# One QK matmul over both halves of a differential-attention head, from a block-diagonal Q tile

## The chip, the cores and the metric

One Trainium2 chip, all 8 of its cores, each running the same program on its own data: a core has one of the 4 sequences and every second block of 128 queries of it. Nothing is exchanged between cores. The metric is the device time of the slowest core in microseconds (us).

Engines in the profile: PE is TensorE's matmuls, PEld its weight loads, DVE is VectorE, ACT is ScalarE, POOL is GpSimd and SP is SyncE. PSUM, which PE writes, has 8 banks of 512 fp32 columns on 128 partitions.

## The reference, cut to what matters

A layer of an encoder: 8 heads of differential attention beside a convolution branch, merged by sigmoid gates, then an MLP. Each head has two query/key halves of 64 dimensions (`c` = 0, 1) and one value of 128 dimensions. For a block of 128 queries the two halves give two softmax matrices, and the second is subtracted with a weight `lam`:

```python
s = jnp.einsum('bhcqd,bhckd->bhcqk', qb, kb).astype(jnp.float32) * scale   # c = 0, 1
s = jnp.where(mask, s, neg)                # chunks of 64, causal
p = jax.nn.softmax(s, axis=-1)
a = p[:, :, 0] - lam * p[:, :, 1]
outs.append(jnp.einsum('bhqk,bhkv->bhqv', a.astype(v.dtype), v[:, :, :kend]))
...
att = rms_norm(att, subln_g[l]) * (1.0 - lam_init)
...
g_att * att + g_conv * conv                # gates: sigmoids of a projection
```

## The kernel before, in words

The program runs in stages: tables and the convolution branch (to 629 us), attention with the gate merge (to about 2150 us), then the output projection, two layer norms and the MLP. The change lies in the attention stage alone.

**Order.** No planner is at work. Each engine executes its instructions in the order in which the Python code issues them. `do()` (L87) issues one instruction, `group()` (L94) a run of matmuls with one signal at its end. Both first issue the waits that follow from a list of what is read and written (`Res` objects). `Eng.wait` (L39) leaves a wait out if the engine has already waited for that count; only PE leaves out waits for its own earlier work, so on DVE, ACT and POOL an instruction that writes what the engine itself wrote before waits for that to complete.

**A head.** Per head h a core has 32 blocks of 128 context tokens; the 16 odd ones are its own query blocks ("own"). `proj_block` (L575) makes Q, K and V of one block in PSUM bank 6 (8 matmuls of 384 columns for an own block, 256 otherwise), then DVE copies V to `VX` (L587) and multiplies by cosine (`ra`, L597) and sine (`rb`, L599), and POOL combines them to `qk_tm` (L601, L603). `finish_block` (L605), put off by one to three blocks (`flush_proj`), transposes on PE into bank 7 (L606 for K, L608 for Q), and DVE copies to `KT` (L610) and `QT` (L613). In `QT` partitions 0 to 63 are half 0 and 64 to 127 are half 1. The blocks of head 0 are projected ahead of the loop, those of head h+1 inside head h, two for each query block j.

**Batches.** `make_batches` (L620) cuts the work of query block j into batches of up to 4 key blocks without a mask ("r"), and one last batch of the two newest key blocks with the mask ("s"). Per head there are 64 r batches (56 of 4 slots, 8 of 2) and 16 s batches. A batch takes three steps:
- `qk` (L639, matmuls at L646): for each half c and each slot one matmul with K as stationary operand (64 rows) and Q as moving operand (64 rows, 128 columns). Half c goes to PSUM bank `2*buf + c`; `buf` alternates over the batches, so banks 0 to 3 hold two batches.
- `ex` (L653): ACT computes the exponentials from PSUM to `PT` (L662, one instruction of both banks; 3 buffers) or, for an s batch, to `PTd` in three instructions (L669, L671, L673).
- `pvmm` (L676, matmuls at L682): for each half and slot P times V (129 columns, the last of ones gives the row sums), summed in banks 4 and 5.

In the loop (L755) the order is `ex(b)`, `qk(b+1)`, `pvmm(b)`. After the first batch of a query block come the transpose of a block of the previous head's result (`att_transpose`, L714, with the copy to `attT` on DVE, L717), a `finish_block` and the next projection. After the last batch come `normalize` (L687: a copy on ACT, L692, then five DVE instructions, the last of which, L701, squares into `junk` for the row sum), another `finish_block` and another projection.

**Gate merge.** At the end of head h, `gates_merge(h-1)` (L720) takes four groups of 512 tokens. PE projects two gates to two banks (L727, 2 x 8 matmuls of 512 columns); ACT takes the sigmoids to `sA` and `sC` (L730, L732); DVE multiplies `sA` by `attT` (L734), `sC` by the convolution result `cm` (L736) and adds (L738). `sA` and `sC` exist once. Then `finalize_head` (L705) takes a square root on ACT and 16 scalings on DVE, and the next head begins. After the last head there is one more gate merge.

At the beginning of the stage POOL sets the ones column of `VX` and clears `PTd` (L550, L551), then issues the loads of the first weights (`load_wqkv`, L553).

## Time and profile before

| | |
|---|---|
| time, median of 2 runs | 2970.72 us (2968.97 to 2972.48) |
| the profiled execution: time | 2969.47 us |
| its span (slowest core, number 7) | 2968.3 us; the cores 2927.7 to 2968.3 |
| busy, whole span | PE 2110.8, PEld 1127.4, DVE 1048.1, ACT 1064.5, POOL 343.1 us |
| mean granted clock of PE, by core | 0.895 to 0.908 |

The profile is of one execution, on its slowest core. A share of the span says little here, since the stages have different limits. PE's matmuls are pipelined, so its busy time is not a measure of how full the array is. "Granted clock" 1.0 is 2.4 GHz for PE, 0.5 is 1.2 GHz. Where a row of a timeline has "x8", eight instructions of a kind follow each other, and its time runs from the first start to the last end; in brackets stands how long the engine sat idle before it, and what ended that.

### The profile page before, as it was taken

How to read it: one execution, taken by the hardware profiler on the slowest of the kernel's cores; microseconds unless marked ns; L12 is line 12 of the kernel's file. 1: busy time of each engine (PE TensorE's matmuls, PEld its weight loads, DVE VectorE, ACT ScalarE, POOL GpSimd, SP SyncE). 2: the span in 40 equal slices, each digit the busy share in tenths (PEclk: the TensorE clock that was granted, in tenths of full speed). 3: DMA queues.
4: the chain of work that ended last, by engine and by line, in shares of the span. 5: the costliest groups of instructions: out<-in, count | busy, mean ns of one | idle time of the engine just before them, and what ended most of it. 6: DMA issues, size and time to landing. Idle time of an engine off the chain costs nothing.

```text
span 2968.3 us, 45707 instructions; the slowest of 8 cores (2927.7 to 2968.3 us)
## 1 busy us (share of the span) xinstructions
PE 2110.8 (71%) x16160; PEld 1127.4 (38%) x16160; DVE 1048.1 (35%) x3098; ACT 1064.5 (36%) x1467; POOL 343.1 (12%) x717
## 2 busy tenths in 40 slices
PE   0799996555776777767777777777636868868684
PEld 0344442223454544445444454545312323323232
DVE  3232323513425243353433425331223262442623
ACT  0111112410564645556465564657513112021220
POOL 1000003113112111121111111100000000000000
PEclk9999997868998989999898999986877979979897
DMA  9300001030001010010101000000084848757564
GB/s 135 56 1 1 1 1 28 1 29 8 5 2 12 2 19 1 1 19 2 19 2 18 2 2 8 2 8 1 8 154 59 127 96 123 118 109 122 100 99 85
DMA packets 125662, 117.68 MB, mean 40 GB/s; under 512 B 43904, under 2 KB 119168, under 8 KB 125312
## 3 DMA queue, kind: packets, MB, share of 16 engines
q0 software_dynamic: 119824, 95.43, 23.2%
q1 hardware_dynamic: 5616, 19.33, 1.9%
q8 instruction: 134, 2.20, 0.3%
q14 instruction: 88, 0.72, 0.1%
HBM read 201.78 MB, written 8.39 MB: 71 GB/s over the span
## 4 chain that ended last, share of the span: by engine, by line
PE 49%; ACT 15%; DVE 15%; DMA 10%; issue 9%; DVEq 1%; another core or an unknown queue 1%; POOL 1%; ACTq 0%; SPq 0%; POOLq 0%
PE P L381 8%; PE P L584 7%; DMA W<-w_ff 7%; PE P L938 6%; ACT PT L662 6%; PE P L682 5%; PE P L918 5%; PE P L727 4%; PE P L646 3%; PE P L355 2%; PE P L351 2%; DVE ra L597 2%; ACT PTd L669 2%; ACT PTd L671 2%; PE P L471 2%
## 5 line engine op out<-in xcount | busy, mean ns | idle before, releaser
L662 ACT ACTIVATE PT<-P,cst 128x1024 bf16<-128x1024 f32 (+1 forms) x512 | 529.7, 1059 | 249.4 <-PE P L646 245.9
L584 PE MATMUL P<-wqkv,xT_bf 128*128 128x256 bf16 (+1 forms) x2048 | 355.6, 321 | 76.4 <-DVE KT L610 42.3
L682 PE MATMUL P<-VX,PT 128*128 128x129 bf16 x3840 | 323.9, 227 | 96.7 <-ACT PT L662 91.0
L918 PE MATMUL P<-h1T,W 128*128 128x512 bf16 x1024 | 252.6, 411 | 89.9 <-ACT hr L923 42.3
L682 PEld LDWEIGHTS P<-VX,PT 128*128 128x128 bf16 x3840 | 238.9, 100 | 167.5 <-issue 148.5
L938 PE MATMUL P<-W,hidT 128*128 128x512 bf16 x1024 | 238.3, 396 | 36.9 <-DMA W<-w_ff 28.3
L584 PEld LDWEIGHTS P<-wqkv,xT_bf 128*128 128x128 bf16 x2048 | 196.3, 103 | 169.0 <-issue 112.0
L646 PE MATMUL P<-QT,KT 64*128 64x128 bf16 x4352 | 247.3, 226 | 4.2 <-ACT sC L732 4.2
L381 PE MATMUL P<-ubuf,diag 128*128 128x512 bf16 x992 | 229.3, 394 | 15.7 <-DVE ubuf L370 15.7
L693 DVE RECIPROCAL nst<-Oc 128x2 f32<-128x2 f32 x128 | 21.3, 166 | 567.1 <-ACT Oc L692 567.1
L601 POOL TENSOR_TENSOR qk_tm<-ra,rb 128x64 bf16<-128x64 f32 (+1 forms) x256 | 98.8, 386 | 984.4 <-DVE attT L717 549.6
L918 PEld LDWEIGHTS P<-h1T,W 128*128 128x128 bf16 x1024 | 104.8, 104 | 236.8 <-issue 138.2
L646 PEld LDWEIGHTS P<-QT,KT 64*128 64x128 bf16 x4352 | 132.8, 96 | 116.4 <-issue 75.8
L938 PEld LDWEIGHTS P<-W,hidT 128*128 128x128 bf16 x1024 | 103.0, 101 | 171.1 <-issue 61.3
L923 ACT ACTIVATE hr<-P,cst 128x512 f32<-128x512 f32 x128 | 87.6, 687 | 199.7 <-PE P L918 188.7
L925 DVE TENSOR_TENSOR hidT<-hr 128x512 bf16<-128x512 f32 x128 | 88.4, 692 | 199.5 <-ACT hr L923 199.5
L381 PEld LDWEIGHTS P<-ubuf,diag 128*128 128x128 bf16 x992 | 97.7, 99 | 147.4 <-issue 35.2
L587 DVE CAST VX<-P 128x128 bf16<-128x128 f32 x256 | 74.1, 290 | 194.7 <-PE P L584 149.8
L847 ACT ACTIVATE bmv<-bmv,cst 128x1 f32<-128x1 f32 x32 | 9.4, 295 | 363.0 <-DVE bmv L845 363.0
L606 PE MATMUL P<-ident_b,qk_tm 128*128 128x128 bf16 x256 | 57.2, 223 | 113.3 <-DVE attT L717 83.8
L682 PE MATMUL P<-VX,PTd 128*128 128x129 bf16 x512 | 54.7, 234 | 115.8 <-ACT PTd L673 115.5
L106 POOL DMA_DIRECT2D W<-w_ff x64 | 56.0, 877 | 694.4 <-PE P L918 409.0
(131 smaller groups left out, 2355.5 us busy)
## 6 DMA issues: line engine op xcount, KB each, us to landing
W<-w_ff POOLq DMA_DIRECT2D x64, 1024.0 KB, 9.7
xT_bf<-xT POOLq DMA_DIRECT2D x16, 512.0 KB, 31.5
xo<-xown SPq DMA_DIRECT2D x16, 512.0 KB, 6.7
y<-r SPq DMA_DIRECT2D x16, 512.0 KB, 2.7
wqkv<-w_in POOLq DMA_DIRECT2D x24, 256.0 KB, 8.1
wgl<-w_in POOLq DMA_DIRECT2D x4, 1024.0 KB, 26.3
wg<-w_in POOLq DMA_DIRECT2D x16, 256.0 KB, 6.3
wpw<-w_pw POOLq DMA_DIRECT2D x2, 1024.0 KB, 12.6
```

The source lines that it names most:

```text
L381: fc = [lambda e, k=k: e.matmul(y_ps.rearrange("p (b t) -> p b t", t=128), dg[:, k, :], ub[:, 4 * tg:4 * tg + 4, 2 + k:2 + k + 128], start ...
L584: group(PE, [lambda e, k=k: e.matmul(pps[:, c0:384], xT_bf[:, k, tb * 128:(tb + 1) * 128], w[:, k, c0:384], start=(k == 0), stop=(k == KC ...
L587: do(DVE, lambda e: e.tensor_copy(out=VX[hb][:, tb, 0:128], in_=pps[:, 256:384]), reads=[bankR[6]], writes=[VXR[hb][tb]])
L601: do(POOL, lambda e: e.tensor_tensor(out=QK[:, cs, 0, :], in0=RA[:, cs, 0, :], in1=RB[:, cs, 1, :], op=ALU.subtract), reads=[rabR[pb]], wr ...
L646: fns.append(lambda e, c=c, i=i, s_=s_: e.matmul(P8[:, 2 * b.buf + c, i * 128:(i + 1) * 128], KT[hb][64 * c:64 * c + 64, s_ * 128:(s_ + 1) ...
L662: do(ACT, lambda e: e.activation(out=pt[:, :, 0:n * 128], in_=stv[:, :, 0:n * 128], func=AF.Exp, bias=cst[:, 0:1], scale=0.125), reads=bk ...
L682: fns.append(lambda e, c=c, i=i, s_=s_: e.matmul(P8[:, 4 + c, 0:129], b.pt[:, c, i * 128:(i + 1) * 128], VX[hb][:, s_, 0:129], start=(b.fi ...
L727: group(PE, [lambda e, k=k: e.matmul(P8[:, bnk, :].rearrange("p (b t) -> p b t", t=128), wg[:, k, off:off + 128], rhs[k], start=(k == 0), ...
L918: group(PE, [lambda e, c=c: e.matmul(P8[:, hb_, :], W1[wi][:, c, fl * 128:(fl + 1) * 128], h1T[:, c, :], start=(c == 0), stop=(c == KC - 1 ...
L923: do(ACT, lambda e: e.activation(out=hr[f % 2][:, :], in_=P8[:, hb_, :], func=AF.Relu, bias=cst[:, 0:1], scale=1.0), reads=[bankR[hb_], co ...
L925: do(DVE, lambda e: e.tensor_tensor(out=hidT[:, f, :], in0=hr[f % 2][:, :], in1=hr[f % 2][:, :], op=ALU.mult), reads=[hrR[f % 2]], writes= ...
L938: fns.append(lambda e, tbl=tbl, fl=fl, f=f: e.matmul(P8[:, tbl, :], hidT[:, f, tbl * 128:(tbl + 1) * 128], W2[wi][:, fl, :], start=(g8 == ...
```

## The change

`QT` becomes a tile of [128, 16 blocks, 2, 128]: half 0 of a query block stands in partitions 0 to 63 of column group 0, half 1 in partitions 64 to 127 of group 1, and the rest is zero (set once, by POOL, at the beginning of the stage). One matmul with all 128 rows of K and 256 columns of this Q then gives both halves of a slot. A batch has 4 (2) such matmuls instead of 8 (4), and its PSUM layout is slot by slot, two slots to a bank; `ex` and `pvmm` follow that layout. The copy to `QT` becomes two copies of 64 partitions.

`QT` takes twice the room. `PT` goes from 3 buffers to 2, the rope buffers (`NRB`) from 4 to 3 with `flush_proj(2)` in the first projection loop, `junk` goes away (its values are written to `dd`, which nobody reads after), and `sA` and `sC` are halved to 256 columns, so that the gate merge of a token group runs in two halves after the same matmuls.

```diff
-    QT = [sbA("QT%d" % i, [128, TOK], BF16) for i in range(2)]
+    QT = [sbA("QT%d" % i, [128, NO, 2, 128], BF16) for i in range(2)]
...
-    PT = [sbA("PT%d" % i, [128, 2, 512], BF16) for i in range(3)]
+    PT = [sbA("PT%d" % i, [128, 4, 2, 128], BF16) for i in range(2)]
...
-    NRB = 4
+    NRB = 3
...
-    sA = sbA("sA", [128, 512], F32)
-    sC = sbA("sC", [128, 512], F32)
+    sA = sbA("sA", [128, 256], F32)
+    sC = sbA("sC", [128, 256], F32)
...
+        do(POOL, lambda e, i=i: e.memset(QT[i][:, :, :, :], 0.0), writes=QTR[i])
...
-                do(DVE, lambda e: e.tensor_copy(out=QT[hb][:, j * 128:(j + 1) * 128], in_=misc_bf[:, 128:256]),
+                do(DVE, lambda e: e.tensor_copy(out=QT[hb][0:64, j, 0, :], in_=misc_bf[0:64, 128:256]),
+                   reads=[bankR[7]], writes=[QTR[hb][j]])
+                do(DVE, lambda e: e.tensor_copy(out=QT[hb][64:128, j, 1, :], in_=misc_bf[64:128, 128:256]),
                    reads=[bankR[7]], writes=[QTR[hb][j]])
...
-        for c in range(2):
-            for i, s_ in enumerate(b.slots):
-                fns.append(lambda e, c=c, i=i, s_=s_: e.matmul(
-                    P8[:, 2 * b.buf + c, i * 128:(i + 1) * 128],
-                    KT[hb][64 * c:64 * c + 64, s_ * 128:(s_ + 1) * 128],
-                    QT[hb][64 * c:64 * c + 64, b.j * 128:(b.j + 1) * 128], start=True, stop=True))
+        for i, s_ in enumerate(b.slots):
+            fns.append(lambda e, i=i, s_=s_: e.matmul(
+                P8[:, 2 * b.buf + i // 2, (i % 2) * 256:(i % 2) * 256 + 256],
+                KT[hb][:, s_ * 128:(s_ + 1) * 128],
+                QT[hb][:, b.j, :, :], start=True, stop=True))
...
+            if n <= 2:
+                src = P8[:, 2 * b.buf, 0:n * 256]
+            else:
+                src = P8[:, 2 * b.buf:2 * b.buf + 2, :]
...
-                    P8[:, 4 + c, 0:129], b.pt[:, c, i * 128:(i + 1) * 128], VX[hb][:, s_, 0:129],
+                    P8[:, 4 + c, 0:129], b.pt[:, i, c, :], VX[hb][:, s_, 0:129],
...
-        do(DVE, lambda e: e.scalar_tensor_tensor(out=junk[:, :], in0=A16[:, j, :], scalar=1.0, in1=A16[:, j, :],
+        do(DVE, lambda e: e.scalar_tensor_tensor(out=d_[:, :], in0=A16[:, j, :], scalar=1.0, in1=A16[:, j, :],
...
-            do(ACT, lambda e: e.activation(out=sA[:, :], in_=P8[:, bA, :], func=AF.Sigmoid, bias=pv[:, 16 + h:17 + h],
...
+            for hh in range(2):
+                hsl = slice(hh * 256, (hh + 1) * 256)
+                tsl = slice(tg * 512 + hh * 256, tg * 512 + (hh + 1) * 256)
+                do(ACT, lambda e: e.activation(out=sA[:, :], in_=P8[:, bA, hsl], func=AF.Sigmoid,
+                                               bias=pv[:, 16 + h:17 + h], scale=1.0), reads=[bankR[bA]], writes=[sAR])
+                do(ACT, lambda e: e.activation(out=sC[:, :], in_=P8[:, bC, hsl], func=AF.Sigmoid,
+                                               bias=pv[:, 24 + h:25 + h], scale=1.0), reads=[bankR[bC]], writes=[sCR])
+                do(DVE, lambda e: e.tensor_tensor(out=sA[:, :], in0=sA[:, :], in1=attT[:, tsl], op=ALU.mult),
+                   reads=attTR[4 * tg:4 * tg + 4], writes=[sAR])
+                do(DVE, lambda e: e.tensor_tensor(out=sC[:, :], in0=sC[:, :], in1=cm[:, h, tsl], op=ALU.mult),
+                   reads=[cmR[h][tg]], writes=[sCR])
+                do(DVE, lambda e: e.tensor_tensor(out=cm[:, h, tsl], in0=sA[:, :], in1=sC[:, :], op=ALU.add),
+                   reads=[sAR, sCR], writes=[cmR[h][tg]])
...
-        flush_proj(3)
+        flush_proj(2)
```

## Rows read from the trace of the kernel before

**Rows 1.** The page, chain that ended last: shares of the span by engine.
```profile
PE 49%; ACT 15%; DVE 15%; DMA 10%; issue 9%; DVEq 1%; another core or an unknown queue 1%; POOL 1%; ACTq 0%; SPq 0%; POOLq 0%
```

**Rows 2.** Stretches: start:end, length, each engine's busy us, granted clock, DMA share, GB/s.
```profile
737.00:2115.00 1378.00, 1003.47 (x11331) 645.36 (x11330) 510.05 (x2075) 803.81 (x1099) 198.94 (x478) 0.92 0.07 7
...
1988.80:2115.00 126.20, 90.08 (x1097) 63.75 (x1098) 25.25 (x117) 91.27 (x126) 0.00 (x0) 0.72 0.03 3
```

**Rows 3.** Timeline of PE inside a query block: start, length, instructions, idle before.
```profile
1410.17 0.63 PE L682 MATMUL P<-VX,PT 128*128 128x129 bf16 x8 [0.46 <-ACT PT L662]
1410.73 0.41 PE L646 MATMUL P<-QT,KT 64*128 64x128 bf16 x8
...
1412.57 0.63 PE L682 MATMUL P<-VX,PT 128*128 128x129 bf16 x8 [0.42 <-ACT PT L662]
...
1415.54 0.29 PE L646 MATMUL P<-QT,KT 64*128 64x128 bf16 x4
```

**Rows 4.** Timeline of ACT, from the first batches of the same query block.
```profile
1408.91 2.12 ACT L662 ACTIVATE PT<-P,cst 128x1024 bf16<-128x1024 f32 x2 [2.38 <-PE P L646]
1411.31 2.12 ACT L662 ACTIVATE PT<-P,cst 128x1024 bf16<-128x1024 f32 x2 [0.28 <-PE P L646]
```

**Rows 5.** Timeline of PE at the boundary before that query block.
```profile
1403.05 0.39 PE L682 MATMUL P<-VX,PTd 128*128 128x129 bf16 x4 [0.41 <-ACT PTd L673]
1403.29 0.22 PE L606 MATMUL P<-ident_b,qk_tm 128*128 128x128 bf16 x1
...
1407.42 1.03 PE L584 MATMUL P<-wqkv,xT_bf 128*128 128x256 bf16 x8
```

**Rows 6.** Line L584: ns min/median/max, first and last start in us, forms.
```profile
L584 PE MATMUL P<-wqkv,xT_bf x2048: 269/323/528, 643.7 to 1965.1; 128*128 128x256 bf16 x94, 128*128 128x384 bf16 x93
```

**Rows 7.** Timeline of DVE at the same boundary.
```profile
1405.68 0.22 DVE L610 COPY KT<-P 128x128 bf16<-128x128 bf16 x1
1405.82 0.21 DVE L613 COPY QT<-P 128x128 bf16<-128x128 bf16 x1
1405.95 0.28 DVE L587 CAST VX<-P 128x128 bf16<-128x128 f32 x1
```

**Rows 8.** Waits of ACT and PE: total us, times, longest us.
```profile
ACT PT L662 <- PE P L646: 245.9, 263, 3.7
PE P L606 <- DVE attT L717: 83.8, 90, 1.0
PE P L584 <- DVE KT L610: 42.3, 41, 1.4
PE P L584 <- DMA wqkv<-w_in: 15.8, 1, 15.8
```

**Rows 9.** Timeline of ACT and DVE in a gate merge, a token group apart.
```profile
1430.00 0.69 ACT L732 ACTIVATE sC<-P,pv 128x512 f32<-128x512 f32 x1 [0.70 <-PE P L727]
...
1433.46 0.69 ACT L732 ACTIVATE sC<-P,pv 128x512 f32<-128x512 f32 x1 [0.39 <-PE P L727]
1434.25 0.69 DVE L736 TENSOR_TENSOR sC<-sC,cm 128x512 f32<-128x512 f32 x1 [0.39 <-ACT sC L732]
1435.04 0.69 DVE L738 TENSOR_TENSOR cm<-sA,sC 128x512 bf16<-128x512 f32 x1
```

**Rows 10.** Groups by line and shape: count, busy us, mean ns, idle us before.
```profile
L662 ACT ACTIVATE PT<-P,cst 128x1024 bf16<-128x1024 f32 x448 | 488.1, 1113 | 225.9 <-PE P L646 223.1
...
L669 ACT ACTIVATE PTd<-P,mb 128x256 bf16<-128x256 f32 x128 | 60.5, 473 | 95.2 <-PE P L646 91.2 <-PE P L682 1.6
...
L671 ACT ACTIVATE PTd<-P,cst 64x256 bf16<-64x256 f32 x128 | 60.1, 469 | 11.8
...
L599 DVE TENSOR_TENSOR rb<-P,sinT 128x256 f32<-128x256 f32 x128 | 54.4, 425 | 13.3
```

**Rows 11.** Timeline of POOL at the beginning of the attention stage.
```profile
629.02 0.24 POOL L550 MEMSET VX<- 128x32 bf16 x1 [75.30 <-ACT cm L474]
629.08 0.61 POOL L551 MEMSET PTd<- 128x512 bf16 x1
```

More of the change, by code:

```diff
@@ L519, in build_program @@
     attTR = [Res() for _ in range(NO)]
-    PT = [sbA("PT%d" % i, [128, 2, 512], BF16) for i in range(3)]
-    PTR = [Res() for _ in range(3)]
-    PTd = [sbA("PTd%d" % i, [128, 2, 256], BF16) for i in range(2)]
+    PT = [sbA("PT%d" % i, [128, 4, 2, 128], BF16) for i in range(2)]
+    PTR = [Res() for _ in range(2)]
+    PTd = [sbA("PTd%d" % i, [128, 2, 2, 128], BF16) for i in range(2)]
     PTdR = [Res() for _ in range(2)]
-    NRB = 4
+    NRB = 3
     ra = [sbA("ra%d" % i, [128, 256], F32) for i in range(NRB)]
@@ L550, in build_program @@
         do(POOL, lambda e, i=i: e.memset(VX[i][:, :, 128:129], 1.0), writes=VXR[i])
-        do(POOL, lambda e, i=i: e.memset(PTd[i][:, :, :], 0.0), writes=[PTdR[i]])
+        do(POOL, lambda e, i=i: e.memset(PTd[i][:, :, :, :], 0.0), writes=[PTdR[i]])
+        do(POOL, lambda e, i=i: e.memset(QT[i][:, :, :, :], 0.0), writes=QTR[i])
     def load_wqkv(h):
@@ L668, in ex @@
             b.pt, b.ptR = pt, PTdR[b.pi]
[L669 to L674 removed]
+            bank = P8[:, 2 * b.buf, :]
+            do(ACT, lambda e: e.activation(out=pt[:, 0, :, :].rearrange("p c q -> p (c q)"), in_=bank[:, 0:256],
+                                           func=AF.Exp, bias=mb[:, b.j:b.j + 1], scale=0.125),
+               reads=bk + [constR], writes=[b.ptR])
+            do(ACT, lambda e: e.activation(out=pt[0:64, 1, :, :].rearrange("p c q -> p (c q)"), in_=bank[0:64, 256:512],
+                                           func=AF.Exp, bias=cst[0:64, 0:1], scale=0.125), reads=bk, writes=[b.ptR])
+            do(ACT, lambda e: e.activation(out=pt[64:128, 1, :, 64:128],
+                                           in_=bank[64:128, 256:512].rearrange("p (c q) -> p c q", c=2)[:, :, 64:128],
+                                           func=AF.Exp, bias=cst[64:128, 0:1], scale=0.125), reads=bk, writes=[b.ptR])
     def pvmm(b):
```

27 lines of the change are left out of this document (6 added, 21 removed).

## The prediction, made before the changed kernel was run

> **What bounds the kernel now.** I read the page's head and chain first. The chain is spread over TensorE 49%, ACT 15% and DVE 15% [rows 1], so the change must be priced where it acts, in the attention stage from 737 to 2115 us. There every engine has slack over the stage as a whole: of 1378 us, PE is busy 1003, ACT 804, DVE 510, at a granted clock of 0.92 [rows 2]. So waits set its pace, and I looked at three places.
>
> Inside a query block the order on PE is PV of one batch, QK of the batch after next, PV, QK. ACT runs two exponentials in 2.12 us, then idles 0.28 us until a QK ends, period 2.40 us [rows 3, 4]. The chain is: exponential (1.11 [rows 10]), PV 0.15 after it, QK of the next batch of that buffer, exponential. PE has 0.42 us idle per period [rows 3]: latency, not PE's throughput, is what counts.
>
> Between query blocks ACT waits 2.38 us [rows 4]. DVE has a queue of work in order (normalise, KT copy, QT copy, VX, two rope products, attT copy), and PE can't go on before the attT copy, in 90 cases [rows 7, 8]. DVE binds there.
>
> Once a head, in the gate merge, PE streams four token groups in 3.45 us each; the chain ACT, DVE, DVE, ACT runs beside it with 0.39 us to spare [rows 9].
>
> **Part 1, QK.** Per full batch 8 matmuls of 64 rows x 128 columns become 4 of 128 x 256. The 8 take 0.41 us from first start to last end, one full-speed matmul of 128 columns takes 0.22 [rows 5], so 7 spacings share 0.19 us, 27 ns each [rows 3]. A 128-column stream at 2.4 GHz takes twice that (8 projection matmuls of 256 columns, 1.03 us less 0.27 for the last, are 0.109 us apart [rows 5, 6], so 128 columns are 0.054). So the two halves already run side by side in the array; fusing them saves no streaming. What it does save is seen at the seams: the last PV starts 0.22 before its end, at 1410.58, and QK starts at 1410.73, 0.15 later; a PV followed by a full-height transpose has 0.24 from first start to the next, with 4 PVs 0.06 apart, so 0.06 [rows 3, 5]. A change between 64-row and 128-row work costs about 0.09 us, before and after each QK. The Trainium skill, TensorEngine Tiling (Array Packing), Key Properties, says that tiles run in parallel and that changing the tiling mode drains the engine; the trace agrees with both, with 27 ns and 0.15 us. Had only the drain held, the halves running one after the other, part 1 would give back some 0.09 us for each QK on the path instead of taking 0.10.
>
> The path that ACT waits for runs from the last PV's start to the last QK's end. Now: 0.15 + 0.41 = 0.56 us. After: 0.06 + 3 x 0.109 + 0.27 = 0.66. A full batch gets 0.10 us later; a two-slot batch (0.15 + 0.29 now [rows 3], 0.06 + 0.109 + 0.27 after) stays. PE's occupancy stays too: 0.15 + 0.19 + 0.15 against 0.06 + 0.33 + 0.11. ACT waited for QK 263 times at L662 [rows 8], some 230 of them full batches (56 of 64 per head are full): 230 x 0.10 = 22 us. At half clock the spacings double, 0.33 more after against 0.19 more now; with 16% of the stage there (granted 0.92 [rows 2]) that is 37 batches x 0.14 = 5 us. Part 1: +27 us; lower end 0 if ACT's pattern takes it up, upper 38, twice the cold share. QK on K=128 needs the zeroed Q halves, so the numbers of the softmax don't change.
>
> Costed at nothing: the exponentials keep their element counts. PT with 2 buffers instead of 3: the exponential waits for a QK that PE issues after the PV that frees the buffer. Three rope buffers and flush_proj(2): the block three earlier has left POOL long before, and PE's projections (1.03 us and more each) cover it. The square now goes to dd, behind an instruction that is waited for anyway.
>
> **Part 2, the QT copy in two.** Each own block now has two copies of 64 partitions. Width in partitions buys nothing (on ACT 64 x 256 takes 469 ns, 128 x 256 473 [rows 10]; DVE shows no such pair, so I carry that over), so the second takes 0.21 too. Both write the same resource, so the second waits for the first on DVE's own semaphore. Independent copies follow each other after 0.13 to 0.14 us (KT to QT to VX [rows 7]); dependent DVE work after its full length plus 0.10 (L736 ends 1434.94, L738 starts 1435.04 [rows 9]). So the added time is between 0.13 and 0.31; I take the upper end, 0.21 + 0.10, since the wait is in the code. Behind it in DVE's queue are VX, both rope products and attT (with no previous head, KT), and PE waits for these (attT 90 times, KT 41 [rows 8]), QK behind PE, ACT behind QK. There are 7 heads x 16 own blocks inside the stage; some are covered at the ends of heads, say 102 count: 102 x 0.31 = 32 us. Bounds: 112 x 0.13 = 15 and 112 x 0.31 = 35. The 16 own blocks of the first head lie under PE's projection and cost nothing.
>
> **Part 3, the gate merge by halves.** sA and sC are 256 wide, so each token group runs its chain twice: sigmoid sA, sigmoid sC, two products, a sum; the next sigmoid waits for the sum. At 256 wide ACT takes 0.47 and DVE 0.43 [rows 10] against 0.69 each: fixed costs are paid twice. First half, from the start of sC: 0.47 + 0.10 + 0.43 + 0.10 + 0.43 + 0.10 = 1.63 to the next sA; sC follows sA after 0.37 (back-to-back exponentials overlap by 0.11 [rows 4]). Second half, from sA: 0.47 + 0.10 + 0.43 for its product, then 0.43 + 0.10 + 0.43 + 0.10 = 2.05. So a group takes 1.63 + 2.05 + 0.37 = 4.05 us, and ACT and DVE bind instead of PE's 3.45: 3 x 0.60 = 1.8 us. The last sC ends 1.63 + 0.37 + 0.47 = 2.47 after its bank is ready, 0.69 before: 1.8 more. Behind it on ACT are the square root of the head and the next head's first exponential, so 3.6 us per merge, 7 times; the last merge ends with the sum, 3.58 after its bank against 2.27 now (1.8 + 1.3 = 3.1). Total 28 us; bounds 24 (the halves overlap better by 0.15 a group) and 34 (none of the ACT overlap).
>
> **Part 4, two memsets.** POOL clears QT (128 x 4096 each) ahead of the first weight loads, for which PE waits 15.8 us [rows 8]. 512 columns take 0.61, 32 take 0.24 [rows 11], so 0.76 ns a column: 3.3 us each, 6.6 us straight on the path. Bounds 3 and 8.
>
> **Sum.** 27 + 32 + 28 + 7 = 94; I take 5 off for the last head, where fuller QK may keep the clock up (a seventh of what rival (b) finds there). 2969.5 + 89 = 3058 for the profiled execution (its span is 2968.3); the median of the runs is 1.3 higher: **3060 us**, 3.0% slower. Low ends: 0 + 15 + 24 + 3 = +42; high ends: 38 + 35 + 34 + 8 = +115.
>
> **Rivals.** (a) The added DVE time is taken up: the second copy goes at 0.13 us and ACT's pattern hides the later QK. Then 15 + 28 + 7 = +50: 3021 us, within 2%. For: ACT has two exponentials in hand at a boundary. Against: it idles 2.38 us after them, and the wait is in the code. 0.17.
>
> (b) The other side, TensorE's clock. The stage's granted clock is 0.92, so 16% of it is at 1.2 GHz; were all of that at 2.4 and PE-bound, 1378 x 0.08 = 110 us would come back, against my +94: 2955 us, not slower. The last head alone is at 0.72 over 126 us, up to 35 us [rows 2]. PE streams twice the QK columns in sequence after the change, so it stands still less. It decides if over 94 of the 110 come back; from 35 on it would bring the time within 2%. Against: the clock falls at the ends of heads, where DVE and ACT hold PE, and those grow longer. The Trainium skill, TensorE: Matmul & The Clock Gate, Part 1, says that activity releases the throttle; by that rule the last head would gain, and the trace neither shows nor excludes it: without projections that head has the lower clock [rows 2]. 0.05, all of it within 2%.
>
> (c) The clock goes the other way: longer boundaries make more cold stretches, in which PV takes twice the time and a full QK comes another 0.14 us later. 5% more of the stage at half clock costs up to 1378 x 0.025 = 35 us: 3095 us. Against: QK has more to stream between two waits. 0.10.
>
> (d) The change does nothing that counts, because the copies and gates lie under other work: 2970 + 7 us. 0.02.
>
> **Chances.** My forecast (3030 to 3085) 0.64. About 2% (60 us) is what a measurement of this kernel can tell from no change. Slower by over that: 0.64 + 0.10 = 0.74. Within: 0.17 + 0.05 + 0.02 = 0.24. Faster 0.02, for a gain that I don't see. The range 3005 to 3095 holds the forecast, (a) and (c).
>
> **What would show it.** Part 1: QK starts 0.06 us after the last PV, its 4 matmuls are 0.109 apart and end 0.60 after the first start; the exponentials' period is 2.50. Right for the seam but wrong for the sum, if the period stays at 2.40. Part 2: two QT copies 0.31 apart, VX 0.13 behind the second, ACT's boundary wait 2.38 to about 2.8. Part 3: the sums of one gate merge come in pairs, a group every 4.05 us, and PE idles before the next head some 3.6 us longer. Part 4: the first projection starts 6.6 us later, at about 650 us against 643.7 [rows 6]. I am wrong if DVE's queue at a boundary isn't followed by PE, or if the granted clock of the stage moves by over 0.02.

## The result, and the profile after

The changed kernel takes 3080.51 us (median of 11 runs) against 2972.13 us (10 runs) for the kernel before: 1.0342 times as long, 95% interval 1.0295 to 1.0389. In some executions the cores of one die show a lower clock and take some per cent longer; the ratios here compare runs without that, which is why 1.0342 is not the quotient of the two medians, and the row of n1_no_fusion in the table below, whose profile had it, is the mean of the undisturbed cores 0 to 3. The ratio makes some 100 us more, where 89 us more had been forecast (3060 us; range 3005 to 3095). The sign, the size and the range held. Not all of the sum's terms did, as will be seen: part 1, part 2 and the clock, which the sum left out, were off by 16, 13 and 25 us, and not in the same direction.

The profiled execution of after took 3081.16 us, with a span of 3080.1 us. The chain that ended last looks much as in [rows 1]; TensorE lost four points to DVE and to issue:

```profile
PE 45%; DVE 17%; ACT 15%; issue 11%; DMA 10%; POOL 1%; DVEq 1%; ACTq 0%; POOLq 0%; SPq 0%
```

The attention stage and its last head, in the same view as [rows 2] (start:end, length, busy us of PE, PEld, DVE, ACT, POOL, granted clock, DMA share, GB/s), on the slowest core of after:

```profile
732.69:2216.62 1483.93, 1048.52 (x9158) 731.09 (x9157) 552.83 (x2260) 815.39 (x1148) 199.30 (x478) 0.91 0.06 6
2094.70:2216.62 121.92, 84.25 (x832) 63.25 (x833) 25.24 (x117) 91.28 (x127) 0.00 (x0) 0.87 0.01 2
```

The stage is 106 us longer at nearly the same granted clock (0.91 against 0.92), yet its last head is 4 us shorter and its clock rose from 0.72 to 0.87. The mean over the stage hides two opposite movements: on core 0 of both kernels, heads 0 to 6 went from 0.95 to 0.92 and the last head from 0.70 to 0.91.

Inside a query block, PE on core 7 (start, length, what, idle before), the counterpart of [rows 3]:

```profile
1457.29 0.63 PE L691 MATMUL P<-VX,PT 128*128 128x129 bf16 x8 [0.41 <-ACT PT L668]
1457.76 0.60 PE L647 MATMUL P<-QT,KT 128*128 128x256 bf16 x4
1458.30 0.63 PE L691 MATMUL P<-VX,PT 128*128 128x129 bf16 x8
1458.77 0.38 PE L647 MATMUL P<-QT,KT 128*128 128x256 bf16 x2
```

QK starts 0.47 us after the first PV instead of 0.56, that is 0.06 behind the last one instead of 0.15, and takes 0.60 instead of 0.41, as forecast. On ACT, the same core, the counterpart of [rows 4]:

```profile
1456.03 2.12 ACT L668 ACTIVATE PT<-P,cst 128x1024 bf16<-128x1024 f32 x2 [0.36 <-PE P L647]
...
1467.59 2.12 ACT L668 ACTIVATE PT<-P,cst 128x1024 bf16<-128x1024 f32 x2 [2.97 <-PE P L647]
```

The wait inside a block went from 0.28 to 0.36 us (forecast 0.38), the one at a boundary from 2.38 to 2.97 (forecast about 2.8). One whole block shows where ACT waits for QK. It is head 3, j = 14 on core 7, at 2.4 GHz throughout in both kernels. Before:

```profile
1392.04 1.11 ACT L662 ACTIVATE PT<-P,cst 128x1024 bf16<-128x1024 f32 x1 [0.22 <-PE P L646]
1395.62 2.12 ACT L662 ACTIVATE PT<-P,cst 128x1024 bf16<-128x1024 f32 x2 [2.46 <-PE P L646]
1398.02 2.12 ACT L662 ACTIVATE PT<-P,cst 128x1024 bf16<-128x1024 f32 x2 [0.28 <-PE P L646]
1400.41 1.11 ACT L662 ACTIVATE PT<-P,cst 128x1024 bf16<-128x1024 f32 x1 [0.28 <-PE P L646]
```

and after (its third row is the one at 1456.03 above):

```profile
1449.48 1.11 ACT L668 ACTIVATE PT<-P,cst 128x1024 bf16<-128x1024 f32 x1 [0.30 <-PE P L647]
1453.56 2.12 ACT L668 ACTIVATE PT<-P,cst 128x1024 bf16<-128x1024 f32 x2 [2.97 <-PE P L647]
...
1458.51 1.11 ACT L668 ACTIVATE PT<-P,cst 128x1024 bf16<-128x1024 f32 x1 [0.36 <-PE P L647]
```

The block took 13.29 us and takes 14.03, copy of `Oc` to copy of `Oc`: 0.51 of the 0.74 come from the boundary wait, 0.08 from each of the three others. So the later QK is paid once for a pair of exponentials, not once a batch. The boundary on PE, as in [rows 5]:

```profile
1464.60 0.22 PE L724 MATMUL P<-ident_b,att 128*128 128x128 bf16 x1 [0.62 <-DVE QT L615]
1465.92 0.22 PE L606 MATMUL P<-ident_b,qk_tm 128*128 128x128 bf16 x1 [1.10 <-DVE attT L726]
1465.97 1.03 PE L584 MATMUL P<-wqkv,xT_bf 128*128 128x256 bf16 x8
```

and DVE at that boundary, as in [rows 7]:

```profile
1463.78 0.22 DVE L610 COPY KT<-P 128x128 bf16<-128x128 bf16 x1
1463.92 0.21 DVE L613 COPY QT<-P 64x128 bf16<-64x128 bf16 x1
1464.23 0.23 DVE L615 COPY QT<-P 64x128 bf16<-64x128 bf16 x1
1464.49 0.29 DVE L587 CAST VX<-P 128x128 bf16<-128x128 f32 x1
...
1465.55 0.22 DVE L726 COPY attT<-P 128x128 bf16<-128x128 bf16 x1
```

The second copy starts 0.31 us after the first, as forecast. But VX starts 0.26 behind the second copy, where [rows 7] have 0.13 between a copy and VX. The split therefore costs 0.31 + 0.13 = 0.44 us a block. PE waits for this queue: first for `QT`, then for `attT`. The waits of that core (total us, times, longest), beside [rows 8]:

```profile
ACT PT L668 <- PE P L647: 306.4, 249, 4.5
...
PE P L606 <- DVE attT L726: 98.0, 90, 1.4
```

ACT's wait for QK grew from 245.9 to 306.4 us in fewer waits. Nearly all of that is at the boundaries between blocks: waits of over 1 us went from 190.1 us (81 of them) to 246.0 (80), the shorter ones from 55.8 (182) to 60.4 (169). In a gate merge, ACT in the chain of halves, the counterpart of [rows 9]:

```profile
1494.85 0.47 ACT L742 ACTIVATE sA<-P,pv 128x256 f32<-128x256 f32 x1 [1.15 <-DVE cm L750]
...
1496.84 0.47 ACT L742 ACTIVATE sA<-P,pv 128x256 f32<-128x256 f32 x1 [1.15 <-DVE cm L750]
...
1498.83 0.48 ACT L742 ACTIVATE sA<-P,pv 128x256 f32<-128x256 f32 x1 [1.15 <-DVE cm L750]
```

Two halves, one token group, take 3.98 us (forecast 4.05; PE's pace before was 3.45), and each waits for the sum of the half before. Groups by line and shape show the fixed costs, as in [rows 10], on the slowest core: the big exponential is unchanged (1115 ns a piece against 1113), and a half of 256 columns costs ACT 476 ns, and DVE 0.43 us, where the whole cost 0.69:

```profile
L668 ACT ACTIVATE PT<-P,cst 128x1024 bf16<-128x1024 f32 x448 | 490.5, 1115 | 295.0 <-PE P L647 290.7 <-ACT PT L668 0.4
...
L742 ACT ACTIVATE sA<-P,pv 128x256 f32<-128x256 f32 x64 | 30.5, 476 | 65.2 <-DVE cm L750 65.1
```

POOL at the beginning of the stage on core 7, as in [rows 11]:

```profile
627.30 3.51 POOL L551 MEMSET QT<- 128x4096 bf16 x1
630.75 0.24 POOL L549 MEMSET VX<- 128x32 bf16 x1
...
631.36 3.51 POOL L551 MEMSET QT<- 128x4096 bf16 x1
634.81 5.32 POOL L106 DMA_DIRECT2D wqkv<-w_in  x6
```

and the line of the first projection on that core, as in [rows 6] (shortest, median and longest in ns, first and last start):

```profile
L584 PE MATMUL P<-wqkv,xT_bf x2048: 269/323/527, 650.2 to 2064.6; 128*128 128x256 bf16 x94, 128*128 128x384 bf16 x93
```

Each fill of `QT` holds POOL for 3.45 us, 6.9 us together, ahead of the first load, and the first projection starts at 650.2 instead of 643.7 on the same core.

**Where the 100 us lie.** Averaged over the 8 cores, from the traces: the first projection starts 4.5 us later, although the stage ahead of it, which is unchanged, ended 1.6 earlier (so the memsets cost 6.1 on this path); from there to the first copy of `Oc` nothing changed (99.4 us in both); from the first `Oc` to the last it is 1373.2 against 1468.4, so +95.2; from there to the end of the last gate merge, a stretch that holds two merges, +6.1; the rest, where nothing was changed, +4.2. Nearly all of it is in that one stretch. The table takes it apart, for every kernel that was run. An own block is timed from one copy of `Oc` to the next. There are 98 such blocks on a core if the first two of each head are left out, heads 0 to 6, j = 2 to 15. For each j I took the median, over heads and cores, of the blocks that had 2.4 GHz throughout; "full clock" is the sum of these medians over the 98 blocks, "above" what the blocks really took beyond it, "low" how many of the 98 had a stretch at 1.2 GHz, "edges" the seven passages from one head's block 15 to the next one's block 1 (six of them hold a gate merge; the first has none), "last" the last head. "Low" is a count, the others are us, means over the cores. The ratio goes by the slowest core, so it is not the sum of the columns.

| kernel | ratio to before, 95% | full clock | above | low | edges | last |
|---|---|---|---|---|---|---|
| before | 1 | 1003.2 | 5.1 | 9.1 | 233.4 | 125.8 |
| after | 1.0342 (1.0295 to 1.0389) | 1059.3 | 30.2 | 23.5 | 254.5 | 118.8 |
| g1_gates | 1.0073 (1.0049 to 1.0097) | 1002.7 | 5.1 | 10.1 | 253.4 | 122.4 |
| q1_copy_wait | 1.0278 (1.0249 to 1.0307) | 1048.4 | 32.6 | 43.8 | 234.5 | 124.8 |
| q2_copy_free | 1.0217 (1.0190 to 1.0243) | 1039.4 | 28.4 | 38.4 | 234.0 | 124.7 |
| q3_copy_columns | 1.0035 (1.0004 to 1.0067) | 1009.3 | 7.6 | 9.4 | 231.0 | 125.7 |
| q6_copy_low | 1.0061 (1.0037 to 1.0084) | 1014.9 | 10.3 | 16.2 | 231.8 | 124.6 |
| q5_copy_fill | 1.0142 (1.0109 to 1.0175) | 1048.4 | 6.9 | 8.4 | 236.1 | 124.4 |
| n1_no_fusion | 1.0374 (1.0343 to 1.0406) | 1052.1 | 35.1 | 49.0 | 256.3 | 124.2 |
| f1_fusion_only | 1.0136 (1.0098 to 1.0174) | 1051.5 | 8.5 | 6.5 | 231.7 | 118.9 |
| f2_fused_transpose | 1.0038 (1.0015 to 1.0062) | 1025.1 | 1.0 | 0.5 | 233.4 | 119.1 |
| v2_later2 | 0.9641 (0.9600 to 0.9682) | 910.9 | -7.3 | 2.4 | 234.2 | 122.7 |
| v3_later2_fused | 0.9711 (0.9679 to 0.9743) | 935.8 | -4.4 | 2.8 | 233.1 | 117.9 |
| v4_after_later2 | 0.9784 (0.9730 to 0.9838) | 921.8 | -4.0 | 0.5 | 252.1 | 116.2 |

For after this reads: blocks at full clock +56.1, above +25.1, edges +21.1, last head -7.0, together +95.3 of the +95.2. For q1_copy_wait they come to 73, where its ratio makes 82.

### The profile page after: what moved, and what is told of

It reads as the page before. It is cut to its first block, busy times and chain, and to the rows that moved or that the text cites. A ratio compares the mean times of both kernels' runs of the same rounds, so it can differ in the third digit from the quotient of the medians.

```text
span 3080.1 us, 42093 instructions; the slowest of 8 cores (3039.8 to 3080.1 us)
## 1 busy us (share of the span) xinstructions
PE 2162.5 (70%) x13984; PEld 1215.4 (39%) x13984; DVE 1097.1 (36%) x3322; ACT 1079.3 (35%) x1531; POOL 350.0 (11%) x719
## 4 chain that ended last, share of the span: by engine, by line
PE 45%; DVE 17%; ACT 15%; issue 11%; DMA 10%; POOL 1%; DVEq 1%; ACTq 0%; POOLq 0%; SPq 0%
PE P L381 7%; PE P L584 7%; DMA W<-w_ff 6%; PE P L950 6%; ACT PT L668 6%; PE P L930 5%; PE P L691 5%; PE P L647 4%; PE P L355 2%; PE P L351 2%; DVE ra L597 2%; ACT PTd L676 2%; ACT PTd L679 2%; PE P L471 2%; PE P L899 2%
## 5 line engine op out<-in xcount | busy, mean ns | idle before, releaser
L584 PE MATMUL P<-wqkv,xT_bf 128*128 128x256 bf16 (+1 forms) x2048 | 362.7, 326 | 82.3 <-DVE KT L610 48.0
L691 PE MATMUL P<-VX,PT 128*128 128x129 bf16 x3840 | 330.5, 230 | 92.7 <-ACT PT L668 91.0
L647 PE MATMUL P<-QT,KT 128*128 128x256 bf16 x2176 | 373.6, 291 | 24.0 <-ACT sC L744 24.0
L691 PEld LDWEIGHTS P<-VX,PT 128*128 128x128 bf16 x3840 | 261.7, 103 | 185.1 <-issue 173.1
L930 PE MATMUL P<-h1T,W 128*128 128x512 bf16 x1024 | 262.7, 424 | 88.2 <-DMA W<-w_ff 43.3
L584 PEld LDWEIGHTS P<-wqkv,xT_bf 128*128 128x128 bf16 x2048 | 198.9, 104 | 173.5 <-issue 111.2
L647 PEld LDWEIGHTS P<-QT,KT 128*128 128x128 bf16 x2176 | 209.8, 104 | 64.5 <-issue 30.7
L606 PE MATMUL P<-ident_b,qk_tm 128*128 128x128 bf16 x256 | 57.2, 223 | 136.3 <-DVE attT L726 97.8
```

What stands on the lines that cost most here:

```text
L584: group(PE, [lambda e, k=k: e.matmul(pps[:, c0:384], xT_bf[:, k, tb * 128:(tb + 1) * 128], w[:, k, c0:384], start=(k == 0), stop=(k == KC ...
L647: fns.append(lambda e, i=i, s_=s_: e.matmul(P8[:, 2 * b.buf + i // 2, (i % 2) * 256:(i % 2) * 256 + 256], KT[hb][:, s_ * 128:(s_ + 1) * 12 ...
L691: fns.append(lambda e, c=c, i=i, s_=s_: e.matmul(P8[:, 4 + c, 0:129], b.pt[:, i, c, :], VX[hb][:, s_, 0:129], start=(b.first and i == 0), ...
L930: group(PE, [lambda e, c=c: e.matmul(P8[:, hb_, :], W1[wi][:, c, fl * 128:(fl + 1) * 128], h1T[:, c, :], start=(c == 0), stop=(c == KC - 1 ...
```

## The experiments

Each edit is against the kernel before unless it says otherwise.

**g1_gates: the gate merge alone.**

```diff
-    sA = sbA("sA", [128, 512], F32)        # sC likewise
+    sA = sbA("sA", [128, 256], F32)
...
+            for hh in range(2):            # two sigmoids, two products, a sum, for each half
```

> The kernel before with the gate merge by halves (sA and sC 256 wide) and nothing else. Theory A (the added ACT and DVE work of the small edits is on the path): a token group takes 4.0 us instead of 3.45, the last sigmoid ends 3.6 us later per merge, 8 merges: +28 us, ratio 1.009. Theory B (the loss comes from the fused QK matmuls; copies and gates lie under other work): under +6 us, ratio under 1.002.

Measured: 1.0073, so +22 us (15 to 29). The edges grew by 20.0 us, 3.3 for each of the six merges in them (the passage from head 0 to head 1, which has none, stayed at 19.1 against 19.3), and the blocks did not move. The two merges behind the last block add 6.1, which is 3.2 and 2.9. Part 3 is confirmed as a cost, a little smaller than forecast.

**q1_copy_wait: the split copy alone.** `QT` keeps its layout.

```diff
-   e.tensor_copy(out=QT[hb][:, j * 128:(j + 1) * 128], in_=misc_bf[:, 128:256])
+   e.tensor_copy(out=QT[hb][0:64, j * 128:(j + 1) * 128], in_=misc_bf[0:64, 128:256])
+   e.tensor_copy(out=QT[hb][64:128, j * 128:(j + 1) * 128], in_=misc_bf[64:128, 128:256])
```

> The kernel before with the copy to QT in two copies of 64 partitions, the second waiting for the first, in the old layout. Theory A as predicted: 0.31 us x 102 query blocks = +32 us, ratio 1.011. Theory A with the spacings seen in the changed kernel (first copy to VX 0.57 us against 0.13): 0.44 x 102 = +45 us, ratio 1.015. Theory B: under +6 us.

Measured: 1.0278, +82 us, far over what either theory had. Blocks at full clock are 45.2 us longer, 0.46 each, close to the 0.44 of the spacings. Another 27.5 us lie above that, nearly all in blocks with a stretch at 1.2 GHz: 43.8 of them instead of 9.1. The same block (j = 11) in heads 2 and 1 of core 0, at full clock and not; columns as in the windows above:

```profile
1194.71:1207.26 12.55, 8.74 (x117) 5.97 (x116) 3.93 (x17) 7.82 (x10) 1.55 (x4) 1.00 0.01 2
1002.54:1015.99 13.45, 10.06 (x118) 6.85 (x117) 3.93 (x17) 7.84 (x11) 1.54 (x4) 0.87 0.01 1
```

Same work, 0.90 us more, and a granted clock of 0.87 instead of 1.00.

**q2_copy_free: the same without the wait.** The second copy writes a resource of its own, so it doesn't wait for the first.

```diff
-   ..., writes=[QTR[hb][j]])      # second copy
+   ..., writes=[QTR2[hb][j]])
```

> As the kernel with the copy in two, but the halves are separate resources, so the second copy doesn't wait for the first. If the wait is the price: the second copy starts 0.13 us after the first and VX 0.13 after that, 0.13 x 102 = +13 us, ratio 1.0045. If two copies of 64 partitions don't overlap with what follows whatever they wait for: VX 0.26 after the second, (0.13 + 0.13) x 102 = +27 us, ratio 1.009. Theory B: no change.

Measured: 1.0217, +64 us, a miss for both theories again. Leaving the wait out brought only 0.09 us a block (1048.4 less 1039.4, over 98). DVE on core 0:

```profile
1410.58 0.22 DVE L611 COPY KT<-P 128x128 bf16<-128x128 bf16 x1
1410.71 0.21 DVE L614 COPY QT<-P 64x128 bf16<-64x128 bf16 x1
1410.95 0.23 DVE L616 COPY QT<-P 64x128 bf16<-64x128 bf16 x1
1411.21 0.29 DVE L588 CAST VX<-P 128x128 bf16<-128x128 f32 x1
```

The spacings are 0.13, 0.24 and 0.26. Without any wait between them, neither the second copy nor VX overlaps what stands ahead of it, while the first copy does overlap KT. (0.24 + 0.26 instead of 0.13 is 0.37 us, and the blocks are 0.37 longer.) What is special about the second copy was left open here: its 64 partitions, being a second instruction at all, or the partition at which it begins.

**n1_no_fusion: after the change, with the QK matmuls of before.** The block-diagonal `QT`, the split copy, the gates in halves, the smaller buffers and the memsets stay; QK is 8 matmuls of 64 rows again, and the layout of PSUM and `PT` with it.

```diff
-                QT[hb][:, b.j, :, :], start=True, stop=True))
+                QT[hb][64 * c:64 * c + 64, b.j, c, :], start=True, stop=True))   # and KT[hb][64 * c:64 * c + 64, ...]
```

> The changed kernel with the QK matmuls as before (64 rows x 128 columns, one PSUM bank for each half, P in the old layout) reading the block-diagonal Q tile; two copies, zeroing, gate halves and fewer buffers stay. Theory A: copies 45 + gates 28 + zeroing 7 = +80 us, ratio 1.027, and the changed kernel is 20 to 27 us slower than it. Theory B: ratio 1.00 to 1.005, so the changed kernel is 85 us slower than it. On the clock: if the fused QK is what raised the granted clock in the last head (0.70 to 0.89) and lowered it in heads 1 to 6 (0.948 to 0.92), here the last head is back at 0.70; if the longer waits did it, it isn't.

Measured: 1.0374 against 1.0342 for after, a miss for both theories. Without the fused matmul the kernel is 9 us slower, not 27 faster; the two intervals overlap, so it may also be no slower. In the table the fused QK makes the blocks 7.2 us longer at full clock, but there are 23.5 low-clock blocks instead of 49.0 and the last head is 5.4 us shorter. Against q1, n1's blocks are 3.7 us longer at full clock: more than that the fewer buffers and the square in `dd` can't have cost there. The last head of n1 on core 0:

```profile
2100.57:2226.25 125.68, 91.05 (x1094) 64.63 (x1094) 23.56 (x111) 90.97 (x125) 0.00 (x0) 0.71 0.01 1
```

Granted clock 0.71; the same stretch of f1_fusion_only, below, has 0.90. f1 has the fused QK and n1 has the rest, so what raises the clock of the last head is the fused QK. Whether it does so by its longer stream of columns or by using all 128 rows, no run separates.

**q3_copy_columns: two copies, cut by columns.**

```diff
+   e.tensor_copy(out=QT[hb][:, j * 128:j * 128 + 64], in_=misc_bf[:, 128:192])
+   e.tensor_copy(out=QT[hb][:, j * 128 + 64:(j + 1) * 128], in_=misc_bf[:, 192:256])   # writes QTR2
```

> The kernel before, with the Q copy in two instructions of all 128 partitions and 64 columns each, the second without a wait for the first. In q2_copy_free (two copies of 64 partitions, no wait) the copy's pieces started 0.24 and 0.26 us apart and the kernel took 1.0217 of the time before. Theory A, a copy of 64 partitions is not overlapped by what follows it: here the spacings are 0.13 us and 0.13 us, so 0.13 us more per own block, 112 blocks x 0.13 = 15 us and few cold blocks more: ratio 1.004 to 1.009. Rival B, any second copy costs a whole copy's latency: spacings of 0.23 to 0.26 us, ratio 1.018 to 1.025.

Measured: 1.0035, a little below theory A's 1.004; blocks 0.06 us longer at full clock. DVE on core 0:

```profile
1402.89 0.22 DVE L611 COPY KT<-P 128x128 bf16<-128x128 bf16 x1
1403.03 0.18 DVE L614 COPY QT<-P 128x64 bf16<-128x64 bf16 x1
1403.12 0.18 DVE L616 COPY QT<-P 128x64 bf16<-128x64 bf16 x1
1403.22 0.28 DVE L588 CAST VX<-P 128x128 bf16<-128x128 f32 x1
```

The spacings are 0.14, 0.09 and 0.10 us. A second copy as such costs next to nothing. Rival B is out.

**q6_copy_low: a second copy of 64 partitions that begins at partition 0.** This separates the two things that differ between q2 and q3.

```diff
+   e.tensor_copy(out=scr[0:64, :], in_=misc_bf[0:64, 128:256])      # read by nobody
    e.tensor_copy(out=QT[hb][:, j * 128:(j + 1) * 128], in_=misc_bf[:, 128:256])
```

> The kernel before with one copy more per own block: partitions 0 to 63 of Q's transpose go to a tile that nobody reads, ahead of the whole copy of Q, without a wait. It has the 64 partitions of q2_copy_free's first copy, but both copies and their neighbours begin at partition 0. In q2_copy_free the second copy (partitions 64 to 127) began 0.24 us behind the first, and VX 0.26 behind the second. Theory A1, an instruction of 64 partitions isn't overlapped by its successor: 0.13 us from KT to the added copy, 0.24 from it to the whole copy, 0.13 to VX: 0.24 us more per own block, 112 x 0.24 = 27 us, ratio 1.008 to 1.016. Theory A2, it is the change of the first partition that isn't overlapped (0 to 64, and back to 0 at VX): three spacings of 0.13 us, 0.13 us more per own block, 15 us, ratio 1.002 to 1.008. The spacings of the trace decide between them. By the Trainium skill, VectorE: DVE Perf Modes, section Two Vector instructions with no wait between them, an instruction is held until all earlier ones are done when its input or output begins in another quadrant of 32 partitions than the last one's did; by that rule A2 holds.

Measured: 1.0061, blocks 0.12 us longer. DVE on core 0:

```profile
1392.17 0.22 DVE L612 COPY KT<-P 128x128 bf16<-128x128 bf16 x1
1392.31 0.21 DVE L615 COPY scr<-P 64x128 bf16<-64x128 bf16 x1
1392.44 0.21 DVE L617 COPY QT<-P 128x128 bf16<-128x128 bf16 x1
1392.57 0.28 DVE L589 CAST VX<-P 128x128 bf16<-128x128 f32 x1
```

Three spacings of 0.13 to 0.14 us: a copy of 64 partitions is overlapped like any other if it begins at partition 0. A1 is out. What costs is the step from partition 0 to 64 and back. The Trainium skill, VectorE: DVE Perf Modes, section Two Vector instructions with no wait between them, has this rule: an instruction whose input or output begins in another quadrant of 32 partitions than the last one's is held, and "A held instruction starts only when every earlier Vector instruction has finished." The four traces of [rows 7], q2, q3 and q6 agree: 0.24 to 0.26 us where the first partition changes, 0.09 to 0.14 where it stays.

**q5_copy_fill: q1 with unread matmuls in PE's two boundary waits.**

```diff
+                fill(3)                    # 3 matmuls of 256 columns, read by nobody
                 att_transpose(b.j)
+                fill(6)
```

> q1_copy_wait (ratio 1.0278) with 9 idle matmuls of 256 columns (128x128 weights, results read by nobody) in the two waits of TensorE at every block's boundary from head 1 on: 3 ahead of the transposition of the attention output (a wait of 0.62 us in q1), 6 behind it (1.10 us). At 0.109 us each they fit in both waits at 2.4 GHz. Theory A, of q1's 82 us some 49 are the two copies themselves (0.44 us in 112 blocks) and some 30 come from TensorE's clock, which is at 1.2 GHz in 50 blocks of core 0 where the kernel before has 16: with the waits filled fewer blocks are at 1.2 GHz (under 25) and the ratio falls to 1.015 to 1.020. Rival B, the low clock of those blocks has nothing to do with the idle boundary: as many cold blocks as in q1, and the ratio stays at 1.028 or rises to 1.040, as the matmuls at 1.2 GHz no longer fit in the waits.

Measured: 1.0142, a little below theory A's 1.015, and rival B is out. The fill on PE, core 0; the waits were 0.62 and 1.10 us and are 0.29 and 0.44 now:

```profile
1402.65 0.49 PE L745 MATMUL P<-xT_bf,ident_b 128*128 128x256 bf16 x3
1403.43 0.22 PE L717 MATMUL P<-ident_b,att 128*128 128x128 bf16 x1 [0.29 <-DVE QT L615]
1403.48 0.82 PE L745 MATMUL P<-xT_bf,ident_b 128*128 128x256 bf16 x6
1404.74 0.22 PE L606 MATMUL P<-ident_b,qk_tm 128*128 128x128 bf16 x1 [0.44 <-DVE attT L719]
```

The blocks at full clock are as long as q1's to 0.1 us (1048.4 in both): the matmuls delay nothing. But low-clock blocks fall from 43.8 to 8.4 and the time above from 32.6 to 6.9. Heads 0 to 6 of core 0 in q1, and then in q5:

```profile
737.40:2059.76 1322.36, 956.01 (x10227) 607.30 (x10227) 519.52 (x2076) 712.99 (x972) 196.84 (x475) 0.91 0.06 7
```

```profile
735.99:2033.67 1297.68, 999.73 (x11037) 645.39 (x11037) 520.11 (x2076) 710.61 (x971) 196.81 (x475) 0.95 0.07 7
```

Added work made the kernel 40 us faster than q1 by the ratios (24 us in the columns of the table), at 0.95 instead of 0.91. So nearly all of q1's 27 us are TensorE's clock, lost because PE stands idle longer at each boundary.

**f2_fused_transpose: the fused QK alone, without a split copy.** The rotated Q and K stand in one tile of 320 columns with 64 zero columns between the two Q halves. Two transposes, one of each half beside the zeros, give the block-diagonal Q, and one copy that begins at partition 0 takes it out. The gates are whole; `sA` and `sC` lie in the rope buffers for that. The smaller buffers of the change stay.

```diff
    fns.append(lambda e: e.transpose(misc_bf[:, 128:256], qk_tm[pb][:, 0:128], ident_b[:, :]))
+   fns.append(lambda e: e.transpose(misc_bf[:, 256:384], qk_tm[pb][:, 64:192], ident_b[:, :]))
...
+   e.tensor_copy(out=QT[hb][:, j, :, :], in_=misc_bf[:, 128:384]...)
```

> The fused QK alone, with none of the change's other three parts: the block-diagonal Q comes from two TensorE transposes of a tile that has a group of 64 zero columns between the Q halves, one copy of 256 columns and all 128 partitions takes it out, the gates are whole again (512 columns) and the fill with zeros is a small one of three tiles. Against before it has one transpose more (0.06 us) and a longer copy per own block, and two GpSimd instructions more in the rotary step. Theory A (the fused matmul itself costs nothing or gives back some 9 us; the time lies in the split copy, the gates and the fill): spacing KT to Q to VX 0.14 and 0.13 to 0.22 us, ratio 0.995 to 1.010. Rival B (the fused QK's 0.08 us in ACT's period is paid in full, as the prediction had it): +27 us and the extra transpose and copy on top, ratio 1.009 to 1.020.

Measured: 1.0038, 11 us, theory A. Blocks are 0.22 us longer at full clock, transposes and the longer copy included, and almost no block has a low clock any more (0.5 of 98). The fused QK is neither a gain nor much of a cost here.

**f1_fusion_only: after, with the other costs lowered.** Gates whole (`sA` and `sC` in the rope buffers, as in f2), memsets behind the first loads, the second copy without a wait. The lines show the last of these.

```diff
-                   reads=[bankR[7]], writes=[QTR[hb][j]])      # second copy
+                   reads=[bankR[7]], writes=[QTR2[hb][j]])
```

> The kernel after the change without three of its costs: the gates whole (512 columns), the fill with zeros behind the first loads, the second copy of Q without a wait for the first. What is left is the fused QK and the two copies of 64 partitions. Theory A (the copies are the cost, the fused QK gives back some 9 us): q2_copy_free's 1.0217 less 0.003, ratio 1.014 to 1.022. Rival B (the fused QK is paid in ACT's period, 27 us): ratio 1.027 to 1.034.

Measured: 1.0136, just below theory A's 1.014; rival B is out. Against q2, which has the same copies, larger buffers and no fused QK, it is 24 us better by the ratios: blocks +12.1 at full clock, above -19.9, edges -2.3, last head -5.8. Its last head on core 0:

```profile
2026.71:2145.23 118.52, 80.02 (x826) 59.84 (x824) 23.48 (x111) 89.50 (x125) 0.00 (x0) 0.90 0.01 1
```

**v2_later2: before, with the boundary moved.** If the boundary wait sets the price of every copy, moving it is worth more than the copies. `att_transpose` and the projection of block 2j are issued two batches later in PE's order.

```diff
-            if b.first and h > 0:
-                att_transpose(b.j)
-            if b.first and h + 1 < NHEADS:
-                flush_proj(1)
-                proj_block(h + 1, 2 * b.j)
+            if b.first:
+                if b.last: side(b)         # the five lines above
+                else: later.append((i + 2, b))
...
+            if later and (i >= later[0][0] or b.last):
+                side(later.pop()[1])       # ahead of pvmm(b)
```

> The kernel before with one thing moved: the transposition of the attention output and the projection of block 2j are issued two groups of QK later, so that TensorE's queue holds QK and PV work while VectorE normalises the block before and copies KT, QT and VX out. If it is the boundary wait that sets what the copies cost (theory A: ACT waits 2.38 us at each boundary of before, as the QK behind the projection is late), the wait falls by up to 1.6 us in the blocks that have enough groups (some 10 of 16 in 6 or 7 heads): 100 us less at most, ratio 0.965 to 0.985. Rival B, the wait only moves to the later place, where the projection stands before another QK: ratio 0.995 to 1.010.

Measured: 0.9641, 3.6% faster than the kernel before, just past theory A's end. ACT on core 0 where the projection now stands:

```profile
1495.48 2.12 ACT L662 ACTIVATE PT<-P,cst 128x1024 bf16<-128x1024 f32 x2 [1.43 <-PE P L646]
```

and its waits for QK over the whole run (total us, times, longest):

```profile
ACT PT L662 <- PE P L646: 123.4, 188, 1.4
```

The boundary wait of 2.38 us became one of 1.43, and ACT's waits for QK are 123.4 us instead of 247.1 on core 0 of before. (Another 16.5 us of short waits stand under the instruction behind QK, L715 or L606, as the profile puts them down.)

**v4_after_later2: the whole change with that move.** Same edit, applied to after.

> The kernel after the change, whole, with the move of v2_later2 (transposition of the attention output and projection of block 2j issued two groups of QK later; v2_later2 took 0.9641 of the time before). Theory A, the split copy and the lost clock were dear because they stand in the boundary wait, which sets the block: with QK work queued ahead of it the 0.44 us a block are hidden in most blocks, and what stays of the change is the gates (22 us), the fill (7 us) and a few blocks too short for the move: 0.9641 + 0.010 to 0.020, ratio 0.972 to 0.985. Rival B, the change costs its 100 us wherever the projection stands: ratio 0.994 to 1.002.

Measured: 0.9784, theory A. The change costs 1.4 points (some 42 us) on top of v2_later2, where it costs 3.4 on top of before. Blocks are 10.9 us longer at full clock than v2's; edges +17.9, last head -6.5. The split copy's 45 us and the clock's 25 have nearly gone: with QK and PV work ahead of it in PE's queue, most blocks no longer wait for DVE's delay. Blocks of j = 2, too short for the move, still pay it (5.61 us in v2, 6.06 in v4).

**v3_later2_fused: f2 with the move.**

> f2_fused_transpose (fused QK, block-diagonal Q from two transposes; ratio 1.0038) with the move of v2_later2 (ratio 0.9641). With the move ACT's period inside the blocks is what is left, so that the fused QK's later start of the exp shows if it does anywhere. Theory A, the fused QK costs some 0.1 us per block of many groups and gives it back in clock: ratio 0.960 to 0.972, within 0.8% of v2_later2. Rival B, ACT's period (0.08 us in some 340 groups) is paid in full now that the boundary no longer hides anything: 27 us and more, ratio 0.973 to 0.980.

Measured: 0.9711, within theory A's range, but the interval (0.9679 to 0.9743) reaches a little into B's. Its blocks are 24.9 us longer at full clock than v2's, 14 more than v4's. So here, with the boundary out of the way, the fused QK with its extra transposes, longer copy and GpSimd steps does show. v2_later2, with the QK of before, is the fastest kernel of all that ran.

## Why the prediction was right, and where its steps failed

**Part 1, +27 us, failed.** The mechanism was there to the hundredth: 0.06 at the seam, matmuls 0.109 apart, 0.60 in all, ACT's wait up by 0.08. What failed is the step "ACT waited for QK 263 times at L662, some 230 of them full batches: 230 x 0.10". It took all 263 waits for one kind. 81 of them are boundary waits, whose end DVE's queue sets; of the others a block has one ahead of its second exponential and one for each later pair, and each grew by 0.08 (the block of head 3 above). In blocks with two full batches the boundary wait takes this up: at j = 4 the wait ahead of the second exponential is 0.23 us in n1 and 0.30 in after, the boundary wait 2.78 and 2.70. That leaves some 18 waits a head (10 blocks have more than two full batches, and there are 8 later pairs), by estimate 7 x 18 x 0.08 = 10 us. Measured at full clock, the blocks are 7.2 us longer than n1's and 10.9 longer than q1's: short blocks came out unchanged (j = 3 and 4: 7.80 us in after, 7.81 in n1), the longest 0.2 longer. (Its upper end was mis-added too: twice the cold share gives 22 + 2 x 5 = 32, not 38.) And what rival (b) had at 0.05 came in part: with the fused QK TensorE kept its clock better, in the last head (0.71 against 0.90, 5 to 7 us) and in the blocks (above: 5 us less in after than in n1, 20 less in f1 than in q2). Clock included, the net of the fused QK is -5 us (after against n1) and -16 us (f1 against q2), by the sums of the table. The Trainium skill, TensorE: Matmul & The Clock Gate, Part 1, says that activity releases the throttle; the low-clock blocks of q5 (8.4 against q1's 43.8) and f1 (6.5 against q2's 38.4) and the last heads agree.

**Part 2, +32 us, failed in size.** The first of its two spacings was right: 0.31 with the wait. The step "Bounds: 112 x 0.13 = 15 and 112 x 0.31 = 35", with "VX 0.13 behind the second", left out that VX behind the second copy would be late as well (0.26 instead of 0.13), since it begins at another partition: 0.44 instead of 0.31, and 45 us in 98 blocks instead of 32 in 102. (The width in partitions, which was carried over from ACT, does buy nothing: 0.21 and 0.23 us for 64, 0.21 for 128.) That the 16 own blocks of the first head cost nothing was right (99.4 us in both).

**The clock, priced as rival (c) at 0.10, was part of it.** Another 25 us came from blocks with a stretch at 1.2 GHz (above: after +25.1, q1 +27.5; in q5, with PE's waits filled, +1.8). Its reason was the one that rival (c) gave, longer boundaries, and its price of up to 35 was about right. "I am wrong if the granted clock of the stage moves by over 0.02" was too coarse a sign: the stage went from 0.92 to 0.91 while its last head rose and its other heads fell.

**Part 3, +28 us, right.** 3.98 a group against 4.05; 20.0 us in the edges of g1, which hold six merges, and 6.1 behind the last block, which are two (head 7's own turn merges head 6, and one more follows the loop), 26 in all. Per merge 3.3 in the edges instead of 3.6, and 2.9 for the very last instead of 3.1.

**Part 4, +7 us, right:** the fills hold POOL for 6.9 us, and the first projection comes 6.1 later behind the end of the stage ahead.

**The sum.** Forecast 27 + 32 + 28 + 7 - 5 = 89. By the table and the trace: the copies 45 (q1, at full clock), the fused QK 11 in the blocks and -7 in the last head, the low clock 25, the gates 21 in the edges and 6 at the end, the memsets 6. That is 107 of the 110 by which the cores of the two profiled executions differ in the mean; the ratio of 1.0342 makes it 102. The total came near partly by luck: part 1 was too dear by 16 us, the copies too cheap by 13, and the clock's 25 were not in the sum at all. The terms costed at nothing were small: n1 against q1 leaves 3.7 us in the blocks for them. The reading that DVE binds at the boundary and that the chain behind it reaches ACT, which set the sign, is what q1, q2, q5 and v4 bear out. Rival (a), a second copy at 0.13 us that is taken up, is refuted by the spacings; (d) by g1, q1 and q2.

**What stays open:** what it is about the fused QK that keeps the clock up, and why after still has 23.5 low-clock blocks where f1, with whole gates and no wait between the copies, has 6.5; no run took these apart.

## What to carry to other kernels

When one in-order engine binds at a boundary, price everything added to its queue by start-to-start spacing to the instruction behind it as well, and look whether the new instruction begins at another partition than its neighbours. Then ask what the engine that waits does with its clock: a few tenths of a us more idle time per boundary can cost half as much again. Here the better fix was to move the wait behind queued work (v2_later2, 3.6%), which hides most of the copy's price (v4_after_later2). And when the time by which an instruction comes later is multiplied by a count of waits, sort the waits by length first: those whose end another engine's queue sets don't grow by it.
